# Overlapping the tiles of a hybrid decoder layer: the next tile's projection, index scores, convolution and threshold search under this tile's feed-forward

### What is the reference?

```python
def decoder_layer(h, p, pos, attn_fn, conv_prev, ffn_prev, ...):
    hn = rmsnorm(h, g_mix)
    q, k, v, qi, ki, wi, glu = project(hn, pos, w_in, g_ik, b_ik)
    a = attn_fn(q, qi, wi, k, v, ki)
    c, conv_state = causal_dwconv(glu, conv_prev, w_dw, b_dw)          # 31 taps, 512 channels
    c = jax.nn.silu(layernorm(c, g_cln, b_cln))
    h = h + jnp.concatenate([a, c], axis=-1) @ w_out                   # 1024 x 1024
    hn = rmsnorm(h, g_ffn)
    u, ffn_state = causal_dwconv(hn @ w_up, ffn_prev, w_fc, b_fc)      # 1024 x 5632, 3 taps
    h = h + (jax.nn.silu(u[..., :D_FF]) * u[..., D_FF:]) @ w_down      # 2816 x 1024
    gate = jax.nn.sigmoid(rmsnorm(h, g_ple) @ w_ple_gate)
    h = h + (p @ w_ple) * gate

def dsa_attend(q, qi, wi, q_pos, k, v, ki, k_pos, topk):
    logits = jnp.einsum('bthd,bsd->bths', qi, ki)                      # 8 index heads of 64
    score = jnp.einsum('bths,bth->bts', jax.nn.relu(logits), wi)
    score = jnp.where(causal[None], score, NEG)
    _, sel = lax.top_k(score, topk)                                    # 256 keys for each query
    ...                                                                # softmax attention over these keys
```

### What does the change do?

Tiles are chained in another order. After the heads of tile g the engines run: output projection of g with the first norm of g + 1 half-way, projection of g + 1 with the second norm of g behind its first pair, the convolution of g + 1 if it is TensorE's, then the feed-forward of g, then the heads of g + 1. The feed-forward runs in two halves of 11 up pairs and 8 down blocks of 11 matmuls each, so that 11 blocks of activations are enough, and every output block is added to the residual twice. In the first up half the index scores of g + 1 are interleaved: one unit (two matmuls of 64 rows) behind every second matmul. VectorE does the convolution of tiles 1 and 2 (`pe_conv` is 4, 0, 0, 4, and for the sample 4, where it was 2, 3, 4, 4, 4), all of `find_bits` and the first block's selection as `background` work: a generator that yields an estimate of what each step takes, and `some(work, us)` draws steps from it until at least `us` are used. The other three selections, the final norm of tile g and the convolution's norm of g + 1 lie in the heads of g + 1. The background's counts share one scratch row, so each count waits for its own end (`step`). All loops but the gathering of pages are unrolled. y is made in place in the residual, stored from there, and the next residual is loaded behind that store; SyncE loads x a second time for the norm ahead of the projection.

The core of the diff. The order of the weights and of TensorE's program:

```diff
+        in_slabs(0)
+        for g in range(N_TILES):
+            out_slabs(g)
+            if g < LAST:
+                in_slabs(g + 1)
+            ffn_slabs(g)
...
-                self.pe_conv = {0: 2, 1: 3}.get(g, 4)
+                self.pe_conv = {0: 4, 1: 0, 2: 0, 3: 4}.get(g, 4)
...
+            for t in tiles[:N_TILES]:
+                if t.g < LAST:
+                    new = tiles[t.g + 1]
+                    out_proj(t, lambda: sum_squares(new, NRM, "ones", KT_D))
+                    in_proj(new, lambda: sum_squares(t, NRM, "ones", KT_D))
+                    conv(new)
+                    units = index(new)
...
+                up(t, 0, units)
+                down(t, 0)
+                up(t, 1, None)
+                down(t, 1)
                 gate(t)
-                sum_squares(t, "ones", KT_D)
+                final = lambda: sum_squares(t, PS[:, 3, :], "ones", KT_D)
+                if t.g < LAST:
+                    heads(new, final)
```

TensorE's heads, whose rounds take in the convolution's means and squares:

```diff
+                if t.g:
+                    pe.wait_ge(gate_done, 8 * t.g)
+                    final()
                 for p, (i, j) in enumerate(PAIRS):
...
+                    if p == 4:
+                        pe.wait_ge(o_used, 4 * t.g + 1)
+                        conv_mean_of(t, PS[:, 2, :])
+                    if p in (5, 6):
+                        sum_squares(t, PS[:, 2, :], "mean512", 4, (p - 5) * 2, (p - 4) * 2)
```

VectorE's background work, and where it is drawn:

```diff
+                    for col, S in zip(cols, scores):
+                        e = S.shape[-1]
+                        step(W.tensor_scalar(junk[0:r, 0:e], S, TRY[0:r, col:col + 1].bitcast(F32), 0.0,
+                                             ALU.is_ge, ALU.add, accum_out=COUNT[0:r, col:col + 1]))
+                        yield 0.29 + e / 960
...
+            def background(t):
+
+                yield from conv(t)
+                blocks = [i for i in range(4) if t.selects[i]]
+                yield from find_bits(P, blocks, [SC[:, i, 0:extent(t, i)] for i in blocks], JUNK)
+                yield from select(t, 0)
+
+            def some(work, us):
+
+                while work and us > 0:
+                    took = next(work, None)
+                    if took is None:
+                        return
+                    us -= took
...
+                for q in range(HALF_FT):
+                    had = 0
+                    for r in range(8):
+                        if units:
+                            had += next(units, "none") is None
+                        if r == 3:
+                            if not had:
+                                some(work, 4.5)
+                            if q:
+                                product(q - 1)
+                    if not had:
+                        some(work, 4.5)
...
+            def down(t, h, work):
+                m0 = before["down", t.g, h]
+                for m in range(KT_D):
+                    some(work, 8)
+                    add(t, m, m0 + m + 1, m % 4)
+
+            def gate(t, work):
                 for k in range(KT_D):
+                    some(work, 6.5)
```

VectorE's heads (the selections drawn by portions of 3, then the two norms):

```diff
+                masks = select(t, 1)
...
+                    if nxt and PAIRS[p + t.ahead][1] == 0:
+
+                        some(masks, 1000)
+                        masks = select(t, i + 2) if i < 2 else None
...
                     ahead(len(nxt))
+                    some(masks, 3)
...
+                    if p == 1 and t.g:
+                        norm(last, 3, H, H, y_full)
+                    if p == 4:
+                        conv_centre(t, PS[:, 2, :])
+                    if p == 7:
+                        conv_scale(t)
```

SyncE's and GpSimd's queues:

```diff
+                if t.g < LAST:
+
+                    sp.wait_ge(o_used, 4 * (t.g + 1))
+                    load_x(tiles[t.g + 1])
+                    load_rope(tiles[t.g + 1])
...
+                pl.wait_ge(o_used, 4 * (g + 1))
+                load_ple(t)
+                if g < LAST:
+                    keys_out(tiles[g + 1])
+                gather(g)
+
+                y_store(t)
+                load_h(tiles[g + 1])
```

1337 lines of the change are left out of this document (734 added, 603 removed).

### What does the profiler show before the change?

The page is one execution under the profiler, slowest core; times in us unless marked ns, Lnnn a source line. Parts: engine busy times, 40 slices in busy tenths (PEclk is TensorE's granted clock), DMA queues, the critical chain, the costliest instruction groups (busy, mean ns, idle before and its releaser), DMA issues.

```text
span 5994.6 us, 51407 instructions
## 1 busy us (share of the span) xinstructions
PE 4886.6 (82%) x15758; PEld 2559.8 (43%) x15758; DVE 2379.4 (40%) x4121; ACT 1310.7 (22%) x3348; POOL 427.2 (7%) x848
## 2 busy tenths in 40 slices
PE   7779998982999989908999989804999997917898
PEld 3334443431544434405444434302644445515698
DVE  2732202288322023996222124997522111491010
ACT  1222201041322011404221013402412101302120
POOL 5100000410000015000000024000000001000000
PEclk9889999995999999959999999957999996855555
DMA  4102212300022223000121232000012226005343
GB/s 149 46 22 70 77 67 91 117 21 0 29 77 73 81 88 116 2 0 1 49 77 69 71 108 90 0 0 1 1 63 77 71 69 139 0 0 140 113 148 115
DMA packets 106360, 379.02 MB, mean 63 GB/s; under 512 B 18416, under 2 KB 34992, under 8 KB 81136
## 3 DMA queue, kind: packets, MB, share of 16 engines
q1 hardware_dynamic: 72752, 304.11, 15.3%
q0 software_dynamic: 33472, 73.12, 4.0%
HBM read 365.48 MB, written 54.26 MB: 70 GB/s over the span
## 4 chain that ended last, share of the span: by engine, by line
PE 69%; DVE 24%; issue 3%; ACT 2%; DMA 2%; POOL 1%; DVEq 0%; ACTq 0%; SPq 0%; POOLq 0%
PE ps L555 41%; DVE arena L1286 13%; PE ps L834 11%; PE ps L657 3%; PE ps L689 2%; PE ps L797 2%; PE ps L756 2%; PE ps L675 2%; DVE arena L1270 2%; PE ps L536 2%; PE ps L851 1%; DVE rstd L1157 1%; PE ps L563 1%; DVE arena L1334 1%; PE ps L775 1%
## 5 line engine op out<-in xcount | busy, mean ns | idle before, releaser
L555 PE MATMUL ps<-arena,weight_ring 128*128 128x512 f32 (+1 forms) x6240 | 2455.6, 564 | 91.7 <-DVE arena L1162 75.9
L555 PEld LDWEIGHTS ps<-arena,weight_ring 128*128 128x128 f32 x6240 | 1228.5, 221 | 1312.5 <-issue 1294.8
L1286 DVE TENSOR_SCALAR_CACHE_REDUCE arena<-arena,threshold_tried 128x640 bf16<-128x640 f32 (+4 forms) x480 | 781.4, 1678 | 0.0
L834 PE MATMUL ps<-arena,weight_ring 128*128 128x512 f32 (+1 forms) x1760 | 691.8, 565 | 23.9 <-DVE arena L1489 23.7
L536 PE MATMUL ps<-squares,const_mats 128*128 128x512 f32 (+1 forms) x360 | 173.7, 629 | 630.3 <-ACT squares L895 630.3
L834 PEld LDWEIGHTS ps<-arena,weight_ring 128*128 128x128 f32 x1760 | 346.5, 221 | 369.2 <-issue 368.8
L1481 DVE SCALAR_TENSOR_TENSOR arena<-arena,ffn_conv_w 128x512 f32<-128x512 f32 (+1 forms) x220 | 144.7, 658 | 904.3 <-ACT arena L1097 904.3
L604 PE MATMUL ps<-glu,raw 128*128 (+1 forms) x1054 | 410.5, 561 | 18.9 <-ACT raw L953 18.9
L536 PEld LDWEIGHTS ps<-squares,const_mats 128*128 128x128 f32 x360 | 69.6, 232 | 732.0 <-ACT squares L895 689.0
L657 PE MATMUL ps<-arena 64*128 64x512 f32 (+3 forms) x640 | 191.9, 629 | 161.3 <-DVE head_chunk_max L1334 133.9
L895 ACT ACTIVATE squares<-residual 128x512 f32<-128x512 f32 (+1 forms) x160 | 86.9, 553 | 1052.8 <-PE ps L536 739.9
(11 more groups left out here) (169 smaller groups left out, 3823.1 us busy)
## 6 DMA issues: line engine op xcount, KB each, us to landing
weight_ring<-in_w_pairs SPq DMA_DIRECT2D x195, 1024.0 KB, 4.8
weight_ring<-in_w_down SPq DMA_DIRECT2D x80, 704.0 KB, 4.0
gathered_k<-in_k_t POOLq DMA_DIRECT2D x256, 64.0 KB, 2.0
gathered_v<-in_v_t POOLq DMA_DIRECT2D x256, 64.0 KB, 2.0
residual<-in_x_t POOLq DMA_DIRECT2D x8, 1024.0 KB, 5.9
gathered_idx<-in_idx_t POOLq DMA_DIRECT2D x256, 32.0 KB, 1.9
out_y<-arena POOLq DMA_DIRECT2D x4, 2048.0 KB, 13.3
arena<-gathered_idx SPq DMA_DIRECT2D x8, 1024.0 KB, 12.6
```

Source lines behind the costliest of these rows:

```text
L555: ins = mm(banks[m][:, 0:t.n], w[:, m, k, :], src[:, k, 0:t.n], start=k == 0, stop=k == KT_D - 1)
L834: ins = mm(PP[m][:, 0:t.n], RING[:, s, k * P:(k + 1) * P], t.af[:, half * HALF_FT + k, 0:t.n], start=half == 0 and k == 0, stop=half == 1 ...
L1286: W.tensor_scalar(junk, S, TRY[0:r, col:col + 1].bitcast(F32), 0.0, ALU.is_ge, ALU.add, accum_out=COUNT[0:r, col:col + 1]).then_inc(dve_st ...
```

### How long did it take before?

| | us |
|---|---|
| median of 3 runs | 5994.92 (5992.48 to 5996.12) |
| the profiled execution's own time | 5996.11 |
| its span, first to last instruction | 5994.6 |
| PE busy | 4886.6 (82%) |
| DVE busy | 2379.4 (40%) |
| ACT busy | 1310.7 (22%) |
| POOL busy | 427.2 (7%) |
| mean granted clock of PE | 0.860 |

### What did the forecast say?

TensorE bounds the feed-forward, VectorE the search and selection, never both at once. Start and tile 0, longer heads, three shortened periods, tile 3's own period and sample sum to -680 us, giving 5316 us, range 5190 to 5480.

### Faster or slower?

Faster: a run takes 11.9% less time than it did.

The changed kernel takes 5280.02 us (median of 4 runs, 5278.51 to 5295.5) against 5994.83 (median of 4) beside it: ratio 0.8814, 95% interval 0.8797 to 0.883. The profiled execution took 5279.81 us, 1.5 above its span. The forecast was 5316, range 5190 to 5480.

A forecast was written before the change was run, and what follows sets the result against it.

The forecast's parts named there:

- What bounds each stage: Between heads: feed-forward bound by TensorE, search and selection by VectorE, never both at once; that is what can be won.
- The new periods: Stages ahead of heads 1 to 3: 827, 857 and 974 us, changes of -255, -297 and -288.
- the waits (52): TensorE waits kept in each period with a next tile, at projection, norms, down halves and gate: 52 us.
- VectorE beneath the up pairs: Second up halves, tiles 1 to 3: VectorE 14.3, 14.9, 13.4 us a pair against 13.73, losing 6, 13, 0 us.
- The rule of the page on VectorE: Search counts: the page's free semaphores would save some 14 us in the sum; the forecast kept 0.12 us a count.
- The heads: Heads of tiles 0 to 3 grow by 22, 40, 45 and 52 us, 159 in all, from selections and norms.
- The clock: Whole kernel up to the sample: granted clock stays near 0.98.
- the slower rival: Overlapped feed-forward: small waits drop the granted clock to 0.5, adding 1359 us, 6675 in all; chance 0.02.
- VectorE or the handshakes set the pace: Overlapped up halves cost 1 us more a pair (45), heads add in series (+125): 5486 us; chance 0.22.
- The heads swallow their new work: Heads: only TensorE's own 48 us are added, 5205 us in all; chance 0.17.
- Serialised: Up pairs with index scores: each of 18 pays VectorE's 12 us on top, 5532 us; chance 0.06.
- Start, tile 3's own period, sample: Kernel's ends: start -9 us, tile 3's period without a next tile +18, sample +8 for page loads and joints.

The follow-up runs named there:

- the serial run: Changed kernel with the next tile's VectorE background run in one piece behind the gate instead of in portions under up, down and gate: 6187.34 us.
- e10: Changed kernel with tile 3's convolution shared, convolution norm under down, two search buffers, and all selections of tiles 1 to 3 in the background: 5120.75 us.
- e7: Changed kernel with tile 3's convolution split between TensorE and VectorE, and 2.2 us background portions in up pairs with index scores: 5224.15 us.

### Why was the prediction right, and where its terms were off?

- **What bounds each stage.** Right, and shown: the serial run puts 903 us back, and VectorE's work alone measures 263, 335 and 324 us for the reckoned 261, 332 and 310.
- **The new periods.** 827, 857, 974 for 815.8, 840.1, 968.1: high by 11, 17, 6. Their closeness is partly luck, since two sizes stood against each other. TensorE is idle 17.3, 21.7 and 22.8 us in these stages, where the waits (52) and VectorE's part (6, 16, 5) came to 58, 68 and 57. It is busy 798.5, 818.4 and 945.3 us, where its work had been put at 769, 789 and 917. Some 14 us a tile are a matter of booking: the sums of the final norm (6.9) and the first head scores (5 to 8) were among the waits and are work. The waits themselves were taken too high from the old kernel: a down half starts after 1.5 us, not 6, the second up half after none, not 2, and the gate after 6.2 where the second norm had been given 12. The other 15 us of TensorE's work aren't split further.
- **VectorE beneath the up pairs.** Taken as 6, 13 and 0 us in the second up halves, measured 0.8, 4.9 and 0.0. TensorE has no gap inside them (151.23 us each); what VectorE is behind stands at their end. Two errors stood against each other here too. The gap of a waiting count is 0.20 us, not 0.12, which makes VectorE slower than I had it. And I multiplied a pair's excess by eleven pairs, where TensorE's banks forgive it at first, as the run with larger portions shows (four to six pairs). The gate, costed at nothing, shows no wait inside it.
- **The rule of the page on VectorE** (the Trainium skill, VectorE: DVE Perf Modes, "The DRAIN you can't avoid": a semaphore after each operation costs nothing extra). Chosen against, rightly: with two buffers 11 us come back and the search is shorter. The page measured a plain copy; by it that run would have shown nothing, and the run took the gap of 0.20 us away.
- **The heads.** +159 reckoned, +182 measured. That blocks of work between the rounds hold TensorE up is shown by four runs. The two score banks are only one of the places: in tile 2's heads 16.2 us are scores that wait for row maxima, 12.3 more waits for the row sums behind a portion and 5.7 for the squares of the norms. In tile 3 I had given 15 us to the selections, 10 to the final norm, and 13 with 6.9 of TensorE's work to the convolution's norm. The runs say 13, 9 and 26. So the term that was sized wrong is the convolution's norm, 26 us for 20 in tile 3, and 21 and 28 in tiles 1 and 2, for which I gave no parts. I priced it by VectorE's 8.5 us and ScalarE's changes of function, while it is a chain of three engines that meets TensorE at three rounds. Tile 2 was worst (+60 for +45).
- **The clock.** I wrote that it would stay near 0.98 up to the sample. It did in the feed-forward, so the slower rival fell there; in the heads it was 0.88 to 0.94, and about 40 of the 158 us of tiles 1 to 3 are that. My reason (a wait of some us in every round, and still 0.98 to 0.99) was taken from rounds in which no single wait was over 1.7 us; now they reach 8.0 to 9.3.
- **Rivals.** "VectorE or the handshakes set the pace" fell: the second up halves lost 5.7 us to VectorE in all, not 1 a pair, and the heads 23 more than forecast, not 125. "The heads swallow their new work" fell by 134 us (48 of TensorE's own work, 182 measured), and e10 shows that it needed the work moved out (heads 1 to 3 at 464 us, 449 before). "Serialised" fell: TensorE's waits by line in the stage ahead of heads 1 show none in the pairs with index scores, and taps among them (e7) cost nothing either.
- **Start, tile 3's own period, sample:** -10 for -9, +13 for +18, -5 for +8. The sample's scores begin 90 us after its first weight matmul, 99 before, so the page loads didn't come later, as I had thought; the 8 us for them and the joints were not there. The spread of that stage among the runs (998 to 1007) is as large. What the loads moved forward and the unrolled loops gave at the start and in tile 0 was not tested apart.

### What carries over to other kernels?

When one engine idles while another works, and the other way round later, the gain of interleaving them is nearly the whole of the shorter work (903 of 922 us here), as long as in each unit of the long engine (here a pair of 13.73 us) the other's portion and its own duties stay below it; measure that with one run in which the portion is too large. Put such portions under stretches with deep buffers: 922 us of VectorE's work cost between 11 us (what the second buffer gave back) and 20 under matmuls with four banks, and 92 us of it cost 42 to 67 in heads with two. A step that several engines hand to one another can cost much more than its busy time where TensorE waits for it (75.5 us in three heads, 21 of them TensorE's own), so place it where the other engines are idle, and read the granted clock of the stage, since a long wait is paid again in slower matmuls.

### What did the runs show of the hardware?

- A VectorE count with an accumulator read, whose semaphore the next one waits for, leaves 0.20 us between the read's start and the next count; where only the count before the last is waited for, no gap is left.
- Stalls from different blocks in one stage don't add up one by one: the selections gave back 42 or 51 us while the convolution's norm stood beside them, and 67 once it was gone, with the granted clock of the heads rising to 0.96 to 0.98 only then.
- During a wait of 6 us the granted clock fell to 0.50, and TensorE's next records ran 1.8 times as long (2.08 for 1.13 us) until it came back some 6 us into the work. In the second up halves, where TensorE never waits inside, the clock is 0.99 to 1.00; with waits of 0.6 to 4.5 us between pairs and up to 20.7 behind them (the larger portions) it was 0.97, 0.93 and 0.91.
